# One turn of a ring of PSUM banks, and the first feature tile of a turned activation rounded straight from its bank, in a two-layer hybrid encoder trunk

## The chip, the cores and the metric

The kernel runs on one core of one Trainium2 chip, as one launch with all inputs in DRAM. The metric is the device time of one execution in microseconds, as the median of several runs; smaller is better. The core's engines are TensorE (PE in the profile; PEld is its weight load), VectorE (DVE), ScalarE (ACT), GpSimd (POOL) and SyncE (SP), which issues most DMAs.

## The reference, cut to what matters

Input and output are 512 tokens of 1024 features in float32. Two layers, each a mixer and a dense SwiGLU feed-forward part, each followed by a LayerNorm over a scaled residual:

```python
for layer in range(2):
    mix = even_mixer(x, ...) if layer % 2 == 0 else odd_mixer(x, ...)
    x = layer_norm(ALPHA * x + mix, ln1_g[layer], ln1_b[layer])
    x = layer_norm(ALPHA * x + (silu(x @ w_gate) * (x @ w_up)) @ w_down, ln2_g[layer], ln2_b[layer])
```

The even mixer is gated linear attention beside windowed softmax attention. The odd mixer is a gated DeltaNet, and its front part is what the change touches:

```python
h = x @ w_in
qkv, beta_l, a, gate = split_cols(h, (3072, 8, 8, 1024))
qkv = silu(causal_dwconv(qkv, conv_w))          # 4 taps along the tokens, per feature
q, k, v = split_cols(qkv, (1024, 1024, 1024))   # q and k are then L2-normalised per head of 128
```

After that, chunked delta-rule products per head, a gated RMSNorm and an output projection.

## The kernel before, in words

**Precision.** Dense products are made in three passes of 4-byte rounded operands. Each operand is split into a high part (rounded) and a low part (the original minus the high part), and a product is high x high, low x high and high x low (lines 1586 to 1588). ScalarE rounds each 1 MB block of weights to `w_hi` (line 776) and GpSimd subtracts to get `w_lo` (line 646). Weight blocks pass through two buffers.

**Banks.** PSUM has 8 banks of 128 x 512. Each engine writes its instructions out by hand, in its own order; `unit_plan()` assigns to every PSUM tile ("unit") a bank, by going through all units in TensorE's order with a ring of banks, and how many units had this bank before. TensorE calls `fill(key)` before the first matmul of a unit, which waits until all units before it in this bank have been taken (`bank_taken`); `done` marks it full; readers call `full(engine, key)` before and `take` with the last reading instruction. VectorE and ScalarE drain their pipe in `full`. The ring changes at four keys:

```python
        if key == ("ba_fm",):
            ring, turn = list(range(6)), 0
        elif key == ("conv", CONV_ORDER[BLOCKS_AT]):
            ring, turn = list(range(4)), 0
        elif key == FILLERS[0, -1]:
            ring, turn = [0, 6, 7, 1, 2, 3, 4, 5], 0
```

Otherwise it is all eight banks in order. The key of the third branch is ("og", 0, 0).

**The convolution stage.** 24 units ("conv", n), one for each 128 features of q, k and v, in `CONV_ORDER` (i = 0 to 23; k first, then q, then v). Each is 24 matmuls of 512 columns. From i = 11 to 18 a set of 32 small Gram products (line 1896) follows each tile; it waits for the SiLU of an earlier tile. For each tile ScalarE scales the bank into an accumulator in `KH` (line 934), VectorE adds three shifted taps from the bank (line 1376, the last of which takes the bank), and ScalarE applies SiLU (line 929). There are two accumulators. From i = 12 (`BLOCKS_AT`) banks 4 and 5 are kept for blocks of a triangular system and 6 and 7 for Gram products, so the tiles have the ring of four. ScalarE writes these blocks to DRAM after tile 11, reads them back re-ordered after tile 12 (line 981) and copies them into banks 4 and 5 after tile 13 (line 987). VectorE solves the system by rows r = 1 to 31 (lines 1352 and 1354), spread over tiles 13 to 22 in between the taps, with a cost that grows with r squared. After tile 23 TensorE goes on with the first half of ("og", 0, 0), a gate projection (12 matmuls), then Gram products, transposes of k, and the rest of the gate projections.

In the kernel before, the units' banks are: tile 11 bank 0; tiles 12 to 23 banks 0, 1, 2, 3, three times over; ("og", 0, 0) bank 0; the two transposes of k banks 1 and 2; ("og", 0, 1) bank 3.

**The turned x.** Three of the four LayerNorms (i = 1, 2, 3) are followed by a projection that needs x with features on partitions. `turn_x` transposes 4 token tiles x 8 feature tiles into eight units ("xT", i, k), one for each feature tile, all complete after the last token tile; eight units take all eight banks, and the two output units of the projection that follows get the banks of ("xT", i, 0) and ("xT", i, 1). Then, for k = 0 to 7: VectorE applies the norm's gain and bias from the bank into `f_ab[:, k % 4]` (line 1097) and takes the bank; ScalarE rounds it to `x_hi` (line 783); the low part `x_lo` is f_ab minus x_hi, made by VectorE for even k (line 1089, after f_ab of k + 1) and by GpSimd for odd k (line 653). f_ab has 4 slots. `fm_block` with `fresh` multiplies as the tiles come: for each k, four matmuls with the high part (two output units, high and low weights, lines 1620 and 1621), then two with the low part (line 1624).

Just before, ScalarE rounds the last weight block's two pieces and GpSimd is at its low part.

Of the kernel before, what the change touches and what calls it, by code (L numbers as in the profile page):

```python
# [35 lines left out]
ACT = mybir.ActivationFunctionType  # L36
AX = mybir.AxisListType.X

P = 128
# [3 lines left out]
KD = D // P  # L43
# [129 lines left out]
def unit_plan():  # L173

    u = []
    tiles = range(NT)

    def ln(i):
        u.extend(("xT", i, k) for k in range(KD))

    def ffn(layer):
        for f in range(0, KF, 2):
            u.extend([("gate", layer, f), ("gate", layer, f + 1), ("up", layer, f), ("up", layer, f + 1)])
        for half in range(2):
            u.extend(("down", layer, half, t) for t in tiles)

    u += [("sq", t) for t in tiles] + [("skv", t) for t in tiles] + [("const", 0), ("const", 1)]
    u += [("gq", 0), ("gq", 1), ("gk", 0), ("gk", 1), ("ga",)]
    for t in tiles:
        u += [("qT", t), ("kT", t)]  # L190
    u += [("a2", 0), ("a2", 1)] + [("gv", t) for t in tiles]
    for t in tiles:
        u += [("score", t, 0), ("score", t, 1), ("kd", t)] + EVEN_FILLERS[t]
        u += [("gattn", t), ("gstate", t, 0), ("gout", t), ("gstate", t, 1), ("probT", t, 0), ("probT", t, 1)]
        if t:
            u += [("oT", 0, t - 1, 0), ("oT", 0, t - 1, 1)]
        u += [("sout", t)]
    u += TAIL_FILLERS[0] + [("oT", 0, NT - 1, 0), ("oT", 0, NT - 1, 1)] + LAST_FILLERS[0]
    u += [("mix", 0, half, t) for half in range(2) for t in tiles if ("mix", 0, half, t) not in FILLED]
    ln(1)  # L200
    ffn(0)
    ln(2)
    for i, n in enumerate(CONV_ORDER):
        u.append(("conv", n))
        if i == 1:
            u.append(("ba_fm",))
        if i == 2:
            u.append(("ba",))
        if i == DECAY_AT:
            u.append(("decay",))  # L210
        if i == GRAM_FROM:
            u += [("gr32", 0), ("gr32", 1)]
        if i == QGRAM_FROM:
            u += [("qg32", 0), ("qg32", 1)]
    for t in tiles:
        def filler(place):
            return [FILLERS[t, place]] if (t, place) in FILLERS else []

        def both(*names):
            return [(name, t, hg) for name in names for hg in range(2)]  # L220

        gram = [("gram", t, 32), ("gram", t, 64)]
        m1, ds = [("m1", t, 32)], [("ds", t, 32)]
        if t == 0:
            u += filler(-1) + gram + both("kTM") + filler(0) + both("vTM", "qk") + filler(1) + m1 + filler(2) + ds
        else:
            u += gram + both("kTM", "vTM") + m1 + both("qk") + ds + filler(1) + both("kS")
        u += [("m1", t, 64), ("tt", t)] + filler(3)
        u += [("oT", 1, t - 1, 0), ("oT", 1, t - 1, 1)] if t else []
        u += [("ds", t, 64)]  # L230
        u += both("o", "u") if t else both("u", "o")
        u += both("kv") if t < NT - 1 else []
    u += TAIL_FILLERS[1] + [("oT", 1, NT - 1, 0), ("oT", 1, NT - 1, 1)]
    u += [("mix", 1, half, t) for half in range(2) for t in tiles if ("mix", 1, half, t) not in FILLED]
    ln(3)
    ffn(1)
    held = {(name, j): 6 + j for name in ("gr32", "qg32") for j in range(2)}
    uses, slots, turn, ring = [0] * 8, {}, 0, list(range(8))
    for key in u:
        if key == ("ba_fm",):  # L240
            ring, turn = list(range(6)), 0
        elif key == ("conv", CONV_ORDER[BLOCKS_AT]):
            ring, turn = list(range(4)), 0
        elif key == FILLERS[0, -1]:
            ring, turn = [0, 6, 7, 1, 2, 3, 4, 5], 0
        elif key == TAIL_FILLERS[1][0]:
            free = [slots[k][0] for k in (("ds", NT - 1, 64), ("oT", 1, NT - 2, 0), ("oT", 1, NT - 2, 1))]
            ring, turn = free + [b for b in ring if b not in free], 0
        if key in held:
            b = held[key]  # L250
        else:
            b = ring[turn % len(ring)]
            turn += 1
        slots[key] = (b, uses[b])
        uses[b] += 1
    return slots


def trunk_kernel(nc, A, out):
# [8 lines left out]
    with ctx:  # L268
# [16 lines left out]
        x_hi = sb("x_hi", [P, KD, SEQ], F32R)  # L285
# [6 lines left out]
        lnc = sb("lnc", [P, 66])  # L292
# [140 lines left out]
        def bank(key):  # L433
            return banks[slot[key][0]]

        def full(e, key):


            if e is nc.vector or e is nc.scalar:
                e.drain()  # L440
            e.wait_ge(bank_full[slot[key][0]], slot[key][1] + 1)

        def taken(e, key):

            e.wait_ge(bank_taken[slot[key][0]], slot[key][1] + 1)
# [26 lines left out]
        def low_part_there(e, i, k):  # L472


            e.wait_ge(s[("x_lo_even", "x_lo_odd")[k % 2]], KD // 2 * i + k // 2 + 1)
# [281 lines left out]
        def _(act):  # L757
# [20 lines left out]

            def round_x(i):

                for k in range(KD):
                    taken(act, ("xT", i, k))
                    act.activation(x_hi[:, k, :], f_ab[:, k % 4, :], ACT.Copy).then_inc(s["x_hi_ready"], 1)

# [146 lines left out]
            for i, n in enumerate(CONV_ORDER):  # L931
# [3 lines left out]
                               scale=convw[:, 9 * KD + n:9 * KD + n + 1]).then_inc(s["conv_raw"], 1)  # L935
# [127 lines left out]
        def _(dve):  # L1063
# [19 lines left out]
            def round_x(i):  # L1083

                gcol = 32 * ((i + 1) % 2) + 8 * ((i - 1) // 2)

                def low(k):
                    dve.wait_ge(s["x_hi_ready"], KD * i + k + 1)
                    dve.tensor_tensor(x_lo[:, k, :], f_ab[:, k % 4, :], x_hi[:, k, :].bitcast(F32), ALU.subtract)\
                       .then_inc(s[("x_lo_even", "x_lo_odd")[k % 2]], 1)  # L1090

                for k in range(KD):
                    full(dve, ("xT", i, k))
                    if k >= 4:
                        low_part_there(dve, i, k - 4)
                    src = bank(("xT", i, k))[:, :]
                    take(dve.tensor_scalar(f_ab[:, k % 4, :], src, lnc[:, gcol + k:gcol + k + 1],
                                           lnc[:, gcol + 16 + k:gcol + 17 + k], ALU.mult, ALU.add), ("xT", i, k))
                    if k % 2:
                        low(k - 1)  # L1100

            def round_o(layer, t):

# [469 lines left out]
        def _(pe):  # L1573
# [7 lines left out]
            def done(ins, key):  # L1581
                ins.then_inc(bank_full[slot[key][0]], 1)
# [13 lines left out]
            def weights(b, kk, c0, width):  # L1596
                n = blocks[b][3]
                at_ = kk * n + c0
                return tuple(w[:, b % 2, at_:at_ + width] for w in (w_hi, w_lo))

            def xcols(k, cols):
                return x_hi[:, k, cols], x_lo[:, k, cols]
# [4 lines left out]
            ALL = slice(0, SEQ)  # L1607

            def fm_block(b, keys, fresh=None, width=P):


                steps = [(n, k) for n in range(len(keys)) for k in range(KD)]
                for k in range(KD) if fresh is not None else ():
                    weights_there(b, k)
                    pe.wait_ge(s["x_hi_ready"], KD * fresh + k + 1)
                    x = xcols(k, ALL)
                    for n in range(len(keys)):
                        ps = fill(keys[n]) if k == 0 else bank(keys[n])
                        w = weights(b, k, n * P, P)
                        pe.matmul(ps[:, :], w[0], x[0], start=k == 0, stop=False)  # L1620
                        pe.matmul(ps[:, :], w[1], x[0], start=False, stop=False)  # L1621
                    low_part_there(pe, fresh, k)
                    for n in range(len(keys)):
                        ins = pe.matmul(bank(keys[n])[:, :], weights(b, k, n * P, P)[0], x[1], start=False, stop=k == KD - 1)  # L1624
                        if k == KD - 1:
                            done(ins, keys[n])
                if fresh is not None:
                    return

                for n, k in steps:  # L1630
                    if n == 0:
                        weights_there(b, k)
                    ps = fill(keys[n]) if k == 0 else bank(keys[n])
                    ins = mm3(ps[:, :], weights(b, k, n * P, P), xcols(k, ALL), k == 0, k == KD - 1)
                    if k == KD - 1:
                        done(ins, keys[n])
# [453 lines left out]
```

## Time and profile before

| | |
|---|---|
| median of 3 runs | 1275.8 us (1275.25 to 1275.97) |
| the profiled execution, its own time | 1274.91 us |
| its span in the profile | 1273.1 us |
| TensorE busy, share of the span | 1250.2 us, 98% |
| VectorE, ScalarE, GpSimd busy | 464.7, 433.5, 597.3 us |
| mean granted clock of TensorE | 0.995 |

Times in timelines are microseconds from the span's start. A row gives start, duration, engine, line, operation, output and inputs, the count of merged instructions, and in brackets how long the engine stood idle before it and what ended the wait. A matmul of 512 columns is shown with 0.39 us, but the next one starts 0.23 us after it; the rate is read from starts. The granted clock is 1.00 at 2.4 GHz and 0.50 at 1.2 GHz.

### The profile page before, as it was taken

Reading aid. Unit: us, or ns where it says so; the run is one execution under the profiler, and the core shown is the slowest. Engines: PE = TensorE matmul, PEld = TensorE weight load, DVE = VectorE, ACT = ScalarE, POOL = GpSimd, SP = SyncE. Lnnn points to the kernel's source line nnn. Section 1 sums busy time; section 2 is a strip of 40 time slices with the busy share of each in tenths; the row PEclk is TensorE's granted clock in tenths of the full one; section 3 lists DMA queues with packets and bytes.
Section 4 is the critical chain, followed back from the end, with each engine's and each line's share of the span. In section 5 each row is a group of like instructions: output and inputs, shape, how many; then the busy total and the mean of one; then the engine's idle time right before and its main releaser. Section 6 shows DMA issues by size and latency. Waiting matters only on the chain.

```text
span 1273.1 us, 17131 instructions
## 1 busy us (share of the span) xinstructions
PE 1250.2 (98%) x7168; PEld 1024.9 (81%) x7168; DVE 464.7 (37%) x780; ACT 433.5 (34%) x601; POOL 597.3 (47%) x284
## 2 busy tenths in 40 slices
PE   9999999999999999999989999999999999999997
PEld 7878787888888888877767888997788888888885
DVE  5548946311011100026667955553621111010105
ACT  4174624222222221224544356452422222221111
POOL 4242245944444343537733446454694444435341
PEclk9999999999999999999989999999999999999999
DMA  9222051333332332233243332122233233324221
GB/s 312 94 67 67 3 161 52 119 99 99 99 99 82 101 132 83 99 100 80 72 133 96 98 102 92 26 68 99 66 100 105 93 100 99 99 83 142 74 99 66
DMA packets 105792, 122.97 MB, mean 97 GB/s; under 512 B 18674, under 2 KB 80308, under 8 KB 105716
## 3 DMA queue, kind: packets, MB, share of 16 engines
q1 hardware_dynamic: 98244, 118.56, 29.3%
q10 hardware_dynamic: 7472, 3.31, 1.0%
q8 instruction: 57, 0.93, 0.3%
q14 instruction: 19, 0.16, 0.0%
HBM read 117.93 MB, written 3.70 MB: 96 GB/s over the span
## 4 chain that ended last, share of the span: by engine, by line
PE 88%; DVE 8%; DVEq 1%; POOL 1%; issue 1%; ACT 1%; ACTq 0%; POOLq 0%
PE bank L1586 27%; PE bank L1587 26%; PE bank L1588 26%; PE bank L1944 3%; DVEq L440 1%; PE bank L1624 1%; PE bank L1620 1%; PE bank L1621 1%; DVE g_S L1282 1%; POOL w_lo L646 1%; DVE stats L1159 1%; DVE x_tm L1157 1%; PE bank L1645 1%; DVE x_tm L1130 1%; PE bank L2034 0%
## 5 line engine op out<-in xcount | busy, mean ns | idle before, releaser
L646 POOL TENSOR_TENSOR w_lo<-w_raw,w_hi 128x1024 fp32r<-128x1024 f32 (+1 forms) x200 | 470.2, 2375 | 540.9 <-ACT w_hi L776 540.8
L1586 PE MATMUL bank<-x_hi,w_hi 128*128 128x512 f32 x880 | 345.5, 393 | 5.4 <-DVE KH L1376 5.4
L1588 PE MATMUL bank<-x_hi,w_lo 128*128 128x512 f32 x880 | 343.4, 390 | 0.0
L1587 PE MATMUL bank<-x_lo,w_hi 128*128 128x512 f32 x880 | 343.4, 390 | 0.0
L776 ACT ACTIVATE w_hi<-w_raw 128x1024 fp32r<-128x1024 f32 (+1 forms) x200 | 196.3, 1032 | 216.1 <-issue 165.6
L1586 PEld LDWEIGHTS bank<-x_hi,w_hi 128*128 128x128 f32 x880 | 165.8, 188 | 40.9 <-DVE KH L1376 5.5
L1588 PEld LDWEIGHTS bank<-x_hi,w_lo 128*128 128x128 f32 x880 | 165.7, 188 | 34.8
L1587 PEld LDWEIGHTS bank<-x_lo,w_hi 128*128 128x128 f32 x880 | 165.8, 188 | 34.1
L1166 DVE TENSOR_TENSOR f_ab<-bank,f_ab 128x512 f32<-128x512 f32 x44 | 30.4, 691 | 363.3 <-PE bank L1588 363.3
L1587 PE MATMUL bank<-w_lo,h_hi 128*128 128x512 f32 x352 | 140.4, 399 | 0.0
L1586 PE MATMUL bank<-w_hi,h_hi 128*128 128x512 f32 x352 | 138.7, 394 | 0.0
L1588 PE MATMUL bank<-w_hi,h_lo 128*128 128x512 f32 x352 | 138.0, 392 | 0.0
L1586 PE MATMUL bank<-w_hi,x_hi 128*128 128x512 f32 (+1 forms) x320 | 124.8, 390 | 0.4 <-POOL w_lo L646 0.3
L1588 PE MATMUL bank<-w_hi,x_lo 128*128 128x512 f32 (+1 forms) x320 | 121.5, 380 | 0.0
L1587 PE MATMUL bank<-w_lo,x_hi 128*128 128x512 f32 (+1 forms) x320 | 121.4, 379 | 0.0
L1157 DVE SCALAR_TENSOR_TENSOR x_tm<-x_tm,bank 128x512 f32<-128x512 f32 x32 | 22.0, 687 | 250.7 <-PE bank L1588 248.9
L811 ACT ACTIVATE h_hi<-f_ab 128x512 fp32r<-128x512 f32 x44 | 27.8, 633 | 187.4 <-DVE f_ab L1166 187.4
L1586 PEld LDWEIGHTS bank<-w_hi,h_hi 128*128 128x128 f32 x352 | 66.1, 188 | 17.2
L1588 PEld LDWEIGHTS bank<-w_hi,h_lo 128*128 128x128 f32 x352 | 66.1, 188 | 15.7
L1587 PEld LDWEIGHTS bank<-w_lo,h_hi 128*128 128x128 f32 x352 | 66.1, 188 | 15.2
L806 ACT ACTIVATE f_ab<-bank 128x512 f32<-128x512 f32 x44 | 26.4, 600 | 142.8 <-PE bank L1588 140.5
L1586 PEld LDWEIGHTS bank<-w_hi,x_hi 128*128 128x128 f32 x320 | 60.2, 188 | 13.8 <-issue 1.6
(278 smaller groups left out, 1254.0 us busy)
## 6 DMA issues: line engine op xcount, KB each, us to landing
w_raw<-ffn_w_gate_dram SPq DMA_DIRECT2D x22, 1024.0 KB, 5.4
w_raw<-ffn_w_up_dram SPq DMA_DIRECT2D x22, 1024.0 KB, 5.3
w_raw<-ffn_w_down_dram SPq DMA_DIRECT2D x20, 1024.0 KB, 5.0
w_raw<-od_w_in_dram SPq DMA_DIRECT2D x16, 1024.0 KB, 5.7
w_raw<-ev_w_in_dram SPq DMA_DIRECT2D x8, 1024.0 KB, 6.3
w_raw<-ev_w_out_dram SPq DMA_DIRECT2D x4, 1024.0 KB, 5.0
w_raw<-od_w_out_dram SPq DMA_DIRECT2D x4, 1024.0 KB, 5.1
x_fm<-x_fm_dram SPq DMA_DIRECT2D x8, 256.0 KB, 6.6
```

The costliest lines, as they stand in the source:

```text
L440: e.drain()
L646: pool.tensor_tensor(w_lo[:, b % 2, c], w_raw[:, b % 2, c], w_hi[:, b % 2, c].bitcast(F32), ALU.subtract).then_inc(w_lo_ready, 1)
L776: act.activation(w_hi[:, i % 2, c], w_raw[:, i % 2, c], ACT.Copy).then_inc(w_hi_ready, 1)
L806: take(act.activation(f_ab[:, j, :], bank(("gate", layer, f + j))[:, :], ACT.Silu), ("gate", layer, f + j))
L811: act.activation(h_hi[:, f + j, :], f_ab[:, 2 + j, :], ACT.Copy).then_inc(s["h_hi_ready"], 1)
L1130: dve.tensor_scalar(x_tm[:, t, c], x_tm[:, t, c], mv[:, t, 0:1], rstd[:, t:t + 1], ALU.subtract, ALU.mult).then_inc(s["z_norm"], 1)
L1157: take(dve.scalar_tensor_tensor(cols, cols, ALPHA, bank(key)[:, :], ALU.mult, ALU.add), key)
L1166: take(dve.tensor_tensor(f_ab[:, 2 + f % 2, :], bank(("up", layer, f))[:, :], f_ab[:, f % 2, :], ALU.mult), ("up", layer, f))
L1586: pe.matmul(out_ap, st[0], mv_[0], start=start, stop=False)
L1587: pe.matmul(out_ap, st[0], mv_[1], start=False, stop=False)
L1588: return pe.matmul(out_ap, st[1], mv_[0], start=False, stop=stop)
L1944: return pe.matmul(o, a, b_, start=True, stop=True)
```

## The change

Three edits. The ring of four banks for tiles 12 to 23 starts at bank 1: tiles 12 to 23 get banks 1, 2, 3, 0, three times over. In the turned x, ScalarE makes the high part of feature tile 0 from the bank, with gain and bias in the same instruction; VectorE makes f_ab of tile 1 first, then that of tile 0 (after ScalarE's part), then its low part, and goes on as before from tile 2. In `fm_block`, the two matmuls with the low part of feature tile k come after the four with the high part of tile k + 1; the last two low parts come at the end.

```diff
         elif key == ("conv", CONV_ORDER[BLOCKS_AT]):
-            ring, turn = list(range(4)), 0
+            ring, turn = [1, 2, 3, 0], 0
...
             def round_x(i):
 
-                for k in range(KD):
+                gcol = 32 * ((i + 1) % 2) + 8 * ((i - 1) // 2)
+                full(act, ("xT", i, 0))
+                act.activation(x_hi[:, 0, :], bank(("xT", i, 0))[:, :], ACT.Identity, scale=lnc[:, gcol:gcol + 1],
+                               bias=lnc[:, gcol + 16:gcol + 17]).then_inc(s["x_hi_ready"], 1)
+                for k in range(1, KD):
                     taken(act, ("xT", i, k))
                     act.activation(x_hi[:, k, :], f_ab[:, k % 4, :], ACT.Copy).then_inc(s["x_hi_ready"], 1)
...
                 def low(k):
+                    taken(dve, ("xT", i, k))
                     dve.wait_ge(s["x_hi_ready"], KD * i + k + 1)
...
-                for k in range(KD):
+                for k in (1, 0, *range(2, KD)):
                     full(dve, ("xT", i, k))
+                    if k == 0:
+                        dve.wait_ge(s["x_hi_ready"], KD * i + 1)
...
-                    if k % 2:
-                        low(k - 1)
+                    if k == 0 or k % 2 and k > 1:
+                        low(k // 2 * 2)
...
-                    low_part_there(pe, fresh, k)
-                    for n in range(len(keys)):
-                        ins = pe.matmul(bank(keys[n])[:, :], weights(b, k, n * P, P)[0], x[1], start=False, stop=k == KD - 1)
-                        if k == KD - 1:
-                            done(ins, keys[n])
+                    for kl in [k - 1] * (k > 0) + [k] * (k == KD - 1):
+                        low_part_there(pe, fresh, kl)
+                        for n in range(len(keys)):
+                            ins = pe.matmul(bank(keys[n])[:, :], weights(b, kl, n * P, P)[0], xcols(kl, ALL)[1],
+                                            start=False, stop=kl == KD - 1)
+                            if kl == KD - 1:
+                                done(ins, keys[n])
```

## Rows read from the trace of the kernel before

**Rows 1.** The page's chain that ended last, shares of the span by engine
```profile
PE 88%; DVE 8%; DVEq 1%; POOL 1%; issue 1%; ACT 1%; ACTq 0%; POOLq 0%
```

**Rows 2.** Waits of TensorE, whole span: us in total, times, longest
```profile
PE bank L1586 <- DVE KH L1376: 5.4, 1, 5.4
PE bank L1620 <- ACT x_hi L783: 2.9, 3, 1.0
```

**Rows 3.** Timeline of TensorE around convolution tiles 11 to 13: start us, us, what
```profile
652.58 0.46 PE L1896 MATMUL bank<-qkv 128*32 128x32 f32 x32
658.45 0.79 PE L1586 MATMUL bank<-x_hi,w_hi 128*128 128x512 f32 x1 [5.42 <-DVE KH L1376]
...
666.54 0.46 PE L1896 MATMUL bank<-qkv 128*32 128x32 f32 x32
...
672.60 0.46 PE L1896 MATMUL bank<-qkv 128*32 128x32 f32 x32
```

**Rows 4.** Windows of one microsecond there; granted clock after the busy columns
```profile
656.00:657.00 1.00, 0.00 (x0) 0.00 (x0) 0.88 (x2) 0.97 (x2) 0.00 (x0) 0.89 0.20 69
663.00:664.00 1.00, 1.00 (x5) 0.81 (x4) 0.00 (x0) 0.00 (x0) 0.00 (x0) 0.69 0.55 58
```

**Rows 5.** Timeline of VectorE, tiles 10 and 11, 18 and 23
```profile
653.68 4.72 DVE L1376 SCALAR_TENSOR_TENSOR KH<-bank,convw,KH 128x511 f32<-128x511 f32 x6
...
703.86 2.32 DVE L1376 SCALAR_TENSOR_TENSOR KH<-bank,convw,KH 128x511 f32<-128x511 f32 x3 [1.18 <-ACT KH L934]
...
736.04 2.31 DVE L1376 SCALAR_TENSOR_TENSOR KH<-bank,convw,KH 128x511 f32<-128x511 f32 x3 [0.20 <-DVE OO L1354]
```

**Rows 6.** Timeline of ScalarE, weight pieces and eviction of tile 23
```profile
656.56 1.99 ACT L776 ACTIVATE w_hi<-w_raw 128x1024 fp32r<-128x1024 f32 x2
...
730.83 0.69 ACT L934 ACTIVATE KH<-bank,convw 128x512 f32<-128x512 f32 x1 [3.25 <-PE bank L1588]
```

**Rows 7.** Timeline of GpSimd, low weights for tiles 14 and 15
```profile
657.68 4.69 POOL L646 TENSOR_TENSOR w_lo<-w_raw,w_hi 128x1024 fp32r<-128x1024 f32 x2 [6.75 <-ACT w_hi L776]
```

**Rows 8.** DMA issues, 640 to 745 us: KB each, median us to landing
```profile
TT<-a_blocks ACTq DMA_DIRECT2D x4, 128.0 KB, 3.6
```

**Rows 9.** Timeline of TensorE, first matmul of ("og", 0, 0)
```profile
730.63 0.39 PE L1586 MATMUL bank<-w_hi,x_hi 128*128 128x512 f32 x1
```

**Rows 10.** Timeline of VectorE, turned x, i = 1
```profile
205.23 1.72 DVE L1097 TENSOR_SCALAR f_ab<-bank,lnc 128x512 f32<-128x512 f32 x2
206.86 1.27 DVE L1089 TENSOR_TENSOR x_lo<-f_ab,x_hi 128x512 fp32r<-128x512 f32 x1
208.22 1.72 DVE L1097 TENSOR_SCALAR f_ab<-bank,lnc 128x512 f32<-128x512 f32 x2
```

**Rows 11.** Line 1089 in the whole trace: ns min/median/max
```profile
L1089 DVE TENSOR_TENSOR x_lo<-f_ab,x_hi x12: 678/681/1271, 206.9 to 909.2; 128x512 fp32r<-128x512 f32 x12
```

**Rows 12.** Timeline of ScalarE, turned x, i = 1
```profile
203.19 1.99 ACT L776 ACTIVATE w_hi<-w_raw 128x1024 fp32r<-128x1024 f32 x2
206.07 0.63 ACT L783 ACTIVATE x_hi<-f_ab 128x512 fp32r<-128x512 f32 x1 [0.89 <-DVE f_ab L1097]
...
209.07 0.64 ACT L783 ACTIVATE x_hi<-f_ab 128x512 fp32r<-128x512 f32 x1 [1.46 <-DVE f_ab L1097]
...
216.12 1.28 ACT L806 ACT_TABLE_LOAD   x1
```

**Rows 13.** Timeline of GpSimd, turned x, i = 1
```profile
205.21 2.37 POOL L646 TENSOR_TENSOR w_lo<-w_raw,w_hi 128x1024 fp32r<-128x1024 f32 x1 [9.04 <-ACT w_hi L776]
207.69 1.58 POOL L653 TENSOR_TENSOR x_lo<-f_ab,x_hi 128x512 fp32r<-128x512 f32 x1
```

**Rows 14.** Timeline of TensorE, turned x, i = 1
```profile
206.80 0.47 PE L1620 MATMUL bank<-x_hi,w_hi 128*128 128x512 f32 x1 [0.96 <-ACT x_hi L783]
...
210.16 0.39 PE L1620 MATMUL bank<-x_hi,w_hi 128*128 128x512 f32 x1
...
218.33 0.39 PE L1586 MATMUL bank<-x_hi,w_hi 128*128 128x512 f32 x1
```

## Prediction, made before the changed kernel ran

> **What bounds the kernel now.** I read the page's chain first: TensorE holds 88% of it [rows 1], so time is won or lost only where TensorE stands still or runs at its lower clock. The list of TensorE's waits comes second [rows 2]: one wait of 5.4 us for a convolution's eviction, and three for the first high part of a turned x, 2.9 us together. The change aims at these two lines. Third, the timelines around both places: where the wait is, what its engine was busy with, and what is next behind it.
>
> **The ring's turn, first end.** Convolution tiles i = 11 and 12 both sit in bank 0, so tile 12 cannot start before VectorE has taken tile 11. VectorE is late there: its six taps run from 653.68 to 658.40 [rows 5], and TensorE starts at 658.45, after 5.42 us of idle [rows 3]. The granted clock is down as well: 0.89 in the microsecond from 656, 0.69 in that from 663 [rows 4], so it is at 0.5 (1.2 GHz, of 2.4) from 656.78 to 663.62, of which 5.17 us lie under matmuls. The price of both together comes from the small Gram products at line 1896: 652.58 to 666.54 is 13.96 us where a tile normally takes 672.60 - 666.54 = 6.06 us [rows 3]. That is 7.90 us: 658.45 - 652.97 = 5.48 us of wait (the small products end their turn 0.39 us after 652.58) and 2.42 us of slow clock.
>
> With the ring [1, 2, 3, 0], tile 12 goes to bank 1, last used by the decay product five tiles before, and starts at 652.97. Can everything else follow 7.90 us earlier? ScalarE is free at 658.55 and tile 12 would be full at 658.64; the low weights for tiles 14 and 15 are done at 662.37, needed at 664.70 [rows 6, 7]. VectorE is free at 658.40. The solver's blocks are read back by DMAs that ScalarE issues after evicting tile 12, at some 658.9 to 661.3 now, landing 3.6 us later [rows 8], and are first wanted after tile 13's eviction, at 665.9: 1 us to spare. So I let all of tiles 12 to 23 and the VectorE work between them move up by 7.90 us.
>
> **The ring's turn, other end.** Twelve tiles go round four banks three times. Before, the last (i = 23) sits in bank 3. After, it sits in bank 0, and the next product of TensorE, the first half of ("og", 0, 0), has bank 0 by the ring that starts there, which isn't turned. So that product must now wait until VectorE has taken tile 23. VectorE is the late engine here: ScalarE evicts tile 23 at 730.83, but VectorE's taps on it start at 736.04 and last 2.31 us [rows 6, 5], because solver rows lie before them; with the last idle of VectorE at 703.86 [rows 5], it works without a gap of note from there. In the kernel before nobody is held up, since bank 0 was taken long ago: TensorE goes on at 730.63 [rows 9].
>
> After: VectorE finishes tile 23 at 738.35 - 7.90 = 730.45; TensorE, done with tile 23 at 722.73, waits 7.8 us and starts ("og", 0, 0) at 730.50, by the 0.05 us of the first wait. That is 0.13 us before the old 730.63: the 7.90 us won are given back. The slow clock comes on top. The idle is longer than the one that brought the clock down in [rows 3, 4], so it falls again. At most the whole low stretch of 6.84 us lies under matmuls (loss 3.42 us), at least none of it (0); the first wait lost 2.42 us, which I take, as the nearest row. The old loss at tile 12 is already inside the 7.90. Behind the waiting product stand the Gram products, the transposes of k and v and the fillers; their partners on ScalarE, VectorE and GpSimd have moved up 7.9 us and TensorE did not wait for them before, so nothing absorbs the delay and nothing adds to it. **Ring: -0.13 + 2.42 = +2.3 us**, bounds -0.1 and +3.3.
>
> **The turned x, three times (i = 1, 2, 3; I show i = 1, the others repeat it).** Before: VectorE writes f_ab 0 and 1 from 205.23, 1.72 us for two [rows 10]; ScalarE rounds tile 0 at 206.07 to 206.70 [rows 12]; TensorE starts at 206.80 and comes to high pass 2 at 210.16 [rows 14]. After, ScalarE reads the bank itself. It is free of its weight pieces at 203.19 + 1.99 = 205.18 [rows 12]; from bank to SBUF with one per-partition operand takes it 0.69 us [rows 6], VectorE with two takes 0.86 (1.72 for two), so I take 0.75, between 0.69 and 0.86: high part 0 at 206.1, 0.6 us sooner.
>
> But TensorE does not start then. The bank of the first output tile is the bank of ("xT", i, 0) (eight turned tiles round eight banks, then the next key), and only VectorE's f_ab 0 releases it. That instruction now comes after f_ab 1 and waits for ScalarE: from 206.15 to 207.0. TensorE starts at 207.05, 0.25 us later than before. Its high passes 0 and 1 and low pass 0 are 10 matmuls: (218.33 - 210.16) / 36 = 0.227 us each [rows 14], and 0.1 us for the restart, to 209.4. Then high pass 2 needs f_ab 2. VectorE makes it after low part 0, and low part 0 is the odd one: 678 to 681 ns mostly, but 1271 ns at most [rows 11], here 206.86 to 208.13 [rows 10]. Beside it GpSimd's low weights run to 205.21 + 2.37 = 207.58, and GpSimd's own next piece takes 1.58 us [rows 13]. So low part 0 finishes 0.55 us after GpSimd lets go, whether it starts at 206.86 or now at 207.05. f_ab 2 still starts at 208.22, ScalarE's high part 2 is still ready at 209.07 + 0.64 = 209.71 [rows 10, 12].
>
> The page GPSIMD Engine Reference of the Trainium skill (section Specifications) says that GpSimd shares its SBUF interfaces with VectorE, in contention with VectorE instructions that have two SBUF inputs. By that rule low part 0 waits in both kernels, and the rows agree (1.27 beside 0.68 us); by it a turn loses the 0.15 us worked out below, without it a turn would win 0.26 us.
>
> So high pass 2 starts at 209.81 instead of 210.16. Before it, 12 matmuls were done and 36 remained; now 10 are done and 38 remain. 209.81 + 0.08 (restart) + 38 x 0.227 = 218.5, against 218.33: **+0.15 us each, +0.45 in all**. The later high parts come 0.5 to 0.9 us ahead of need and stay hidden. Bounds per turn: -0.26 if low part 0 took 0.68 us (then TensorE's own start at 207.05 rules: 48 x 0.227 + 0.1 = 218.07), +1.4 if it misses GpSimd's gap (rival below). The Identity function has no row. The Copy that it replaces runs without a table load, Silu behind it takes one of 1.28 us [rows 12]; I cost none and keep one as a rival. The Trainium skill's page ScalarE: Activation LUTs (section Table sets) says that identity is in every set, by which none is needed; no row here shows it. No DMA is moved, and GpSimd's low parts and its waits are the same.
>
> **Sum.** The profiled execution has 1274.91 us, a span of 1273.1 and 1.8 around it; the median of the runs is 1275.8, 0.9 above. +2.3 + 0.45 = +2.75: 1277.7 in the profile's terms, **1278.6 us** against the median. The order of the low passes moves no work: 48 matmuls of a fresh block stay 48.
>
> **Rivals.**
> - *The ring gives and nobody takes back* (faster). If VectorE took tile 23 before TensorE needed bank 0, the 7.90 us would stay: 1275.8 - 7.9 + 0.45 = 1268.4. It decides from the point where VectorE's end of tile 23 lies before 722.7, 7.8 us sooner than I have it. For it: GpSimd and ScalarE work move too and could shorten row work. Against it: between 703.86 and 738.35 VectorE shows no idle to be won. A part of it, 3 us, is likelier than all. 0.06.
> - *The clock does not fall, or is back at once*, in the second wait. Then -0.13 + 0.45: 1276.1. For it: nothing but that one wait is a single case. 0.14.
> - *Low part 0 misses the gap.* If it starts after 207.58, GpSimd's own low part goes first (1.3 us). The margin is 207.58 - 207.05 = 0.5 us; it decides if ScalarE's first part takes over 1.2 us, and a table load of 1.28 us [rows 12] would do that. Three times 1.3: 1275.8 + 2.3 + 0.45 + 3.9 = 1282.5. 0.09.
> - *The blocks come late.* The read-back lies beside a weight transfer; each microsecond past the 1 us to spare and past VectorE's small idles (1.2 us at 703.86) delays tile 23 and TensorE by as much: 1278.6 to 1280.6. 0.09.
> - *Nothing changes at tile 12* is excluded by the bank numbers.
>
> **How the numbers follow.** My forecast holds 0.62; its own range is 1277.5 to 1280.0, from a clock loss of 1.7 to 3.3 us and 0 to 0.3 us per turn. To leave out no more than 2 in 10, the low end reaches to 1276.6 towards the no-fall case, the high end to 1280.8 over the late blocks. 0.2% is 2.6 us, about what a measurement of this kernel can tell from no change, so the line runs at 1278.35, inside my forecast's range. Of the 0.62, 0.40 lie above it and 0.22 below; late blocks 0.07 above and 0.02 below, missed gap 0.09 above; no-fall 0.14 below. Slower 0.56, same 0.38, faster 0.06.
>
> **What would show it.** Right: no wait for KH at tile 12, and Gram products at line 1896 6.06 us apart throughout; one wait of 7 to 8 us of TensorE for KH in front of the first filler, released by VectorE's last tap; a granted clock of 0.5 there; in the turned x, TensorE released by f_ab instead of x_hi, a start 1.2 us after the transposes, low part 0 still near 1.2 us, and a short wait in front of high pass 2. Wrong: tile 23 taken early, or full clock behind the long wait, or a table load in front of the Identity.

## The result and the profile after

| | before | after |
|---|---|---|
| median of 9 runs each, same chip | 1275.8 us | 1279.31 us (1277.83 to 1280.55) |
| ratio after to before | | 1.0026, interval 1.0018 to 1.0035 |
| the profiled execution, its own time and span | 1274.91, 1273.1 us | 1280.55, 1278.4 us |

The changed kernel is slower by 3.5 us, against a forecast of 2.8. The profiled execution was the slowest of its nine; its span is 5.3 us longer.

The waits of TensorE in the kernel after (us in total, times, longest):

```profile
PE bank L1593 <- DVE KH L1383: 7.6, 1, 7.6
PE bank L1627 <- DVE f_ab L1104: 3.9, 3, 1.3
PE bank L1905 <- DVE GT L1430: 2.1, 2, 1.9
```

The wait of 5.4 us at tile 12 and the three for x_hi [rows 2] are gone; 7.6 us for the same line of VectorE, 3.9 us for f_ab and a new wait of 1.9 us stand in their place. The timeline of TensorE after, around tile 11 and at the end of the convolution:

```profile
655.85 0.33 PE L1905 MATMUL bank<-qkv 128*32 128x32 f32 x16 [1.93 <-DVE GT L1430]
...
656.62 0.50 PE L1593 MATMUL bank<-x_hi,w_hi 128*128 128x512 f32 x1
...
662.29 0.46 PE L1905 MATMUL bank<-qkv 128*32 128x32 f32 x32
...
668.35 0.46 PE L1905 MATMUL bank<-qkv 128*32 128x32 f32 x32
...
726.15 0.39 PE L1595 MATMUL bank<-x_hi,w_lo 128*128 128x512 f32 x1
734.16 0.80 PE L1593 MATMUL bank<-w_hi,x_hi 128*128 128x512 f32 x1 [7.63 <-DVE KH L1383]
734.76 0.63 PE L1594 MATMUL bank<-w_lo,x_hi 128*128 128x512 f32 x1
...
740.16 1.09 PE L1994 MATMUL bank<-eye,qkv 128*128 128x128 f32 x8
```

Tile 12 starts right behind the Gram products (656.62), and from 662.29 on these products come 6.06 us apart, as in [rows 3] only from 666.54 on. At the other end the first product of ("og", 0, 0) waits 7.63 us, and its first matmuls come 0.43 us apart instead of 0.23. The transposes of k, up to which the loss is measured below, stand in the kernel before at:

```profile
735.15 1.09 PE L1985 MATMUL bank<-eye,qkv 128*128 128x128 f32 x8
```

The windows of the kernel after there (the granted clock stands behind the five busy columns):

```profile
730.00:731.00 1.00, 0.00 (x0) 0.00 (x0) 0.97 (x2) 0.00 (x1) 1.00 (x2) 0.62 0.00 0
...
734.00:737.00 3.00, 2.84 (x7) 2.26 (x8) 2.87 (x6) 2.36 (x4) 2.26 (x2) 0.50 0.85 207
737.00:738.00 1.00, 1.00 (x6) 0.83 (x5) 0.72 (x3) 0.00 (x0) 0.00 (x0) 0.97 0.88 285
```

Through the idle stretch the clock falls to 0.50 (1.2 GHz, of 2.4) and is back at 737, 2.9 us into the matmuls. VectorE after, before tiles 10 and 11 and at tile 23:

```profile
646.06 1.30 DVE L1419 TENSOR_TENSOR EE<-EE,GU 128x512 f32<-128x512 f32 x2 [6.50 <-DMA GU<-dec_rows_out]
...
657.60 4.72 DVE L1383 SCALAR_TENSOR_TENSOR KH<-bank,convw,KH 128x511 f32<-128x511 f32 x6
...
730.44 1.16 DVE L1361 TENSOR_REDUCE OO<-SS 128x31 f32<-128x961 f32 x1
731.79 2.32 DVE L1383 SCALAR_TENSOR_TENSOR KH<-bank,convw,KH 128x511 f32<-128x511 f32 x3 [0.20 <-DVE OO L1361]
```

The last solver row (r = 31, 961 elements) ends at 731.6, the taps on tile 23 follow it, and 734.11 is where TensorE goes on. The first of these rows is the one that I had not foreseen: VectorE stood idle for 6.50 us until the decay rows, a small table that the kernel writes to DRAM and reads back re-ordered, had landed. In the kernel before that was 1.93 us:

```profile
640.22 1.29 DVE L1412 TENSOR_TENSOR EE<-EE,GU 128x512 f32<-128x512 f32 x2 [1.93 <-DMA GU<-dec_rows_out]
```

The issues of DMAs between 630 and 650 us (KB each, median us to landing) show the four transfers landing after 5.4 us in the kernel after and after 2.8 us before:

```profile
GU<-dec_rows_out ACTq DMA_DIRECT2D x4, 128.0 KB, 5.4
...
GU<-dec_rows_out ACTq DMA_DIRECT2D x4, 128.0 KB, 2.8
```

ScalarE's queue needs longer to issue the last two of them, 2.46 us in the kernel after and 0.91 before:

```profile
637.23 2.46 ACTq L969 DMA_DIRECT2D GU<-dec_rows_out  x2
...
635.96 0.91 ACTq L965 DMA_DIRECT2D GU<-dec_rows_out  x2
```

What VectorE does next moves with it: the six taps from 653.68 [rows 5] to 657.60, and GT, for which the Gram products of TensorE wait 1.93 us and, half way through, 0.17 us more. Up to the convolution the kernel after was 1.27 us late (the table load at 612.17). Tile 12 would so have started at 652.97 + 1.27 = 654.24; it starts 2.38 us after that.

The first turned x, in five timelines: TensorE before (the last transposes) and TensorE, VectorE, ScalarE and GpSimd after:

```profile
203.61 2.23 PE L1720 MATMUL bank<-eye,x_tm 128*128 128x128 f32 x16 [0.38 <-DVE x_tm L1130]
```

```profile
204.41 2.23 PE L1729 MATMUL bank<-eye,x_tm 128*128 128x128 f32 x16 [0.38 <-DVE x_tm L1137]
207.96 0.47 PE L1627 MATMUL bank<-x_hi,w_hi 128*128 128x512 f32 x1 [1.32 <-DVE f_ab L1104]
...
210.54 0.50 PE L1627 MATMUL bank<-x_hi,w_hi 128*128 128x512 f32 x1
...
219.40 0.39 PE L1593 MATMUL bank<-x_hi,w_hi 128*128 128x512 f32 x1
```

```profile
206.02 0.81 DVE L1104 TENSOR_SCALAR f_ab<-bank,lnc 128x512 f32<-128x512 f32 x1
207.00 0.81 DVE L1104 TENSOR_SCALAR f_ab<-bank,lnc 128x512 f32<-128x512 f32 x1 [0.17 <-ACT x_hi L783]
207.84 1.07 DVE L1094 TENSOR_TENSOR x_lo<-f_ab,x_hi 128x512 fp32r<-128x512 f32 x1
209.01 1.72 DVE L1104 TENSOR_SCALAR f_ab<-bank,lnc 128x512 f32<-128x512 f32 x2
```

```profile
206.06 0.78 ACT L783 ACTIVATE x_hi<-bank,lnc 128x512 fp32r<-128x512 f32 x1
```

```profile
206.01 2.36 POOL L646 TENSOR_TENSOR w_lo<-w_raw,w_hi 128x1024 fp32r<-128x1024 f32 x1 [9.05 <-ACT w_hi L776]
208.32 1.75 POOL L653 TENSOR_TENSOR x_lo<-f_ab,x_hi 128x512 fp32r<-128x512 f32 x1
```

From the last sixteen transposes to the first matmul behind the fresh block it is 219.40 - 204.41 = 14.99 us; before it was 14.72 (203.61 to 218.33). The other two turns have 14.98 and 14.92 against 14.78 and 14.69: +0.70 us in all. No table load stands in front of the Identity.

### The profile page after: what moved, and what is told of

Read it like the earlier page. It is cut to its first block, busy times and chain, and to the rows that moved or that the text cites. A ratio compares the mean times of both kernels' runs of the same rounds, so it can differ in the third digit from the quotient of the medians.

```text
span 1278.4 us, 17149 instructions
## 1 busy us (share of the span) xinstructions
PE 1250.6 (98%) x7168; PEld 1024.9 (80%) x7168; DVE 464.1 (36%) x780; ACT 433.9 (34%) x601; POOL 597.5 (47%) x284
## 4 chain that ended last, share of the span: by engine, by line
PE 85%; DVE 10%; POOL 1%; issue 1%; DVEq 1%; ACT 1%; DMA 1%; ACTq 0%; POOLq 0%
PE bank L1593 25%; PE bank L1594 25%; PE bank L1595 25%; PE bank L1953 3%; DVE KH L1383 1%; PE bank L1627 1%; PE bank L1632 1%; PE bank L1628 1%; DVEq L440 1%; DVE g_S L1289 1%; POOL w_lo L646 1%; DVE OO L1361 1%; DVE SS L1359 1%; DVE stats L1166 1%; DVE x_tm L1164 1%
```

## The experiments

I use four numbers of each profile. *Start* is how much later than in the first profile of before a fixed point ahead of all changed code comes (a table load of ScalarE at 149.71 us there). *Turns* is the sum of the three stretches, less before's 44.19 us. *Idle* is VectorE's idle time before the decay rows; they are called late where it is over 4 us, and in time where it is under 2.5. *Ring* is how much the shift against before grows between the table loads at 612.17 and 834.13 us there, that is, over the convolution's late tiles and the first gate projections.

| run | median us | start | turns | idle | ring |
|---|---|---|---|---|---|
| before | 1275.8 | 0 | 0 | 1.93 | 0 |
| after | 1279.31 | +0.78 | +0.70 | 6.50 | +3.76 |
| e1 ring alone | 1277.31 | +0.45 | 0 | 2.21 | +2.50 |
| e2 turned x alone | 1276.63 | +0.90 | +0.73 | 2.29 | +0.33 |
| e3 both rings | 1267.83 | +0.73 | -0.03 | 2.22 | -7.84 |
| e4 both rings, turned x | 1268.67 | +0.47 | +0.76 | 2.36 | -7.82 |
| e5 after, TensorE kept busy | 1277.0 | +0.48 | +0.67 | 5.46 | +1.40 |
| e6 after again | 1279.77 | +0.94 | +0.67 | 5.84 | +3.44 |
| e7 low parts two later | 1273.03 | +0.65 | +2.50 | 6.14 | -4.22 |
| e8 order of low passes | 1269.98 | +1.10 | +0.71 | 6.07 | -5.88 |
| e9 before again | 1276.15 | +0.13 | +0.04 | 2.04 | -0.28 |
| e10 e3 again | 1267.8 | +1.13 | 0 | 5.66 | -6.33 |
| e11 after again | 1279.95 | +0.49 | +0.64 | 4.76 | +2.66 |
| e12 e8 again | 1270.06 | +1.24 | +0.70 | 2.46 | -7.37 |

The kernel before, run beside them, had medians of 1275.75 (e1 to e4), 1275.98 (e5 to e8) and 1275.71 us (e9 to e12).

**e1, the ring alone.**

```diff
         elif key == ("conv", CONV_ORDER[BLOCKS_AT]):
-            ring, turn = list(range(4)), 0
+            ring, turn = [1, 2, 3, 0], 0
```

> Only the turn of the ring of four, the turned x as before. Theory A (the wait at tile 12 moves to the first gate projection and the clock falls in both): 2.3 to 3.3 us slower than before, 1278.1 to 1279.1; TensorE waits 7.6 to 7.9 us for KH in front of (og, 0, 0), granted clock 0.5 there. Theory B (the loss sits in the turned x, the ring is even): within 0.5 us of before. Theory C (a late read-back of the decay rows, seen in the profiled execution of the changed kernel as 6.5 us of idle VectorE before its first use, is a part of the loss): the profile shows VectorE idle 5 us or more there; if it shows about 2 us instead, as in the kernel before, lateness is a matter of the single execution.

Ratio 1.0013, interval 1.0004 to 1.0022: 1.6 us slower, where I had expected 2.3 to 3.3. In the profiled execution the decay rows were in time, the wait and the clock came as expected, and the ring lost 2.50 us. Why the median shows less is not found. TensorE's timeline in this run, the first product of ("og", 0, 0) and the transposes of k:

```profile
730.97 0.80 PE L1586 MATMUL bank<-w_hi,x_hi 128*128 128x512 f32 x1 [7.62 <-DVE KH L1376]
...
738.09 1.09 PE L1985 MATMUL bank<-eye,qkv 128*128 128x128 f32 x8
```

730.97 less this run's late start of 0.46 us is 730.51: -0.12 us against [rows 9], where I had -0.13. From there to the transposes it is 7.12 us; before it was 4.52 (730.63 to 735.15). So the slow clock (granted 0.50 from 731 to 736) costs 2.60 us, and the ring 2.5.

**e2, the turned x alone**: the changed kernel with the ring line put back.

> Only the edits of the turned x, the ring as before. Theory A (ScalarE's earlier high part is worth nothing, since f_ab 0 releases the bank and f_ab 2 still comes after low part 0): 0.5 to 0.8 us slower than before, 1276.3 to 1276.6, with 14.9 to 15.0 us from the last sixteen transposes to the end of the fresh block where before has 14.7 to 14.8. Theory B (the turned x carries the whole loss): 3 us slower.

Ratio 1.001, interval 1.0001 to 1.0019. That is 0.9 us slower, against the 0.5 to 0.8 expected; the turns lose 0.73 us. TensorE waits 5.4 us for KH at tile 12, as in [rows 2], and three times for f_ab, 4.0 us in all.

**e3 and e4, both rings turned**: the ring that begins with ("og", 0, 0) is relabelled in the same way (0, 1, 2, 3 become 1, 2, 3, 0), without the turned x (e3) and with it (e4).

```diff
         elif key == FILLERS[0, -1]:
-            ring, turn = [0, 6, 7, 1, 2, 3, 4, 5], 0
+            ring, turn = [1, 6, 7, 2, 3, 0, 4, 5], 0
```

> The ring of four starts at bank 1 as in the changed kernel, and the ring that follows is relabelled in the same way (banks 0, 1, 2, 3 become 1, 2, 3, 0), so that (og, 0, 0) has the bank of tile 20 and not of tile 23; turned x as before. Theory A (the 7.9 us are won at tile 12 and given back only through that one bank): 7.9 us faster than before, 1267.9, no wait of TensorE for KH at either place, no low clock. Rival D (VectorE, late with the taps and the solver's rows, holds TensorE up at the next thing it needs from it: transposes of v, scaled Grams): a wait of some us behind the Gram products and only 2 to 5 us won.

> The changed kernel with the following ring relabelled too, that is both rings and the edits of the turned x. Theory A: 0.5 to 0.8 us slower than the kernel with both rings and the old turned x, about 1268.5; the difference of these two is a second measure of the turned x. Theory B (turned x carries 3 us): about 1271.

Ratios 0.9941 (0.9928 to 0.9953) and 0.9944 (0.9931 to 0.9956); the medians, 1267.83 and 1268.67 us, are those expected. TensorE in e3 at tile 12 and at the end of the convolution:

```profile
653.32 0.46 PE L1896 MATMUL bank<-qkv 128*32 128x32 f32 x32
653.70 0.50 PE L1586 MATMUL bank<-x_hi,w_hi 128*128 128x512 f32 x1
...
659.38 0.46 PE L1896 MATMUL bank<-qkv 128*32 128x32 f32 x32
...
723.24 0.39 PE L1588 MATMUL bank<-x_hi,w_lo 128*128 128x512 f32 x1
723.46 0.39 PE L1586 MATMUL bank<-w_hi,x_hi 128*128 128x512 f32 x1
```

Neither wait is there, and the clock is 1.00 around both places. At the next table load behind the gate products (739.04 us in before) the shift has gone from +0.74 to -7.16: the 7.90 us of [rows 3] stay. With bank 1 for ("og", 0, 0), last taken by VectorE with tile 20, TensorE no longer asks for tile 23 there, although VectorE is as late with it as in e1; it ends 7.74 us after TensorE has gone on at 723.46:

```profile
728.88 2.32 DVE L1376 SCALAR_TENSOR_TENSOR KH<-bank,convw,KH 128x511 f32<-128x511 f32 x3 [0.20 <-DVE OO L1354]
```

So VectorE's lateness at the end of the convolution was never on the path by itself; the bank put it there.

**e5, TensorE kept busy in the wait**: 32 matmuls whose result nobody reads, into the bank of tile 20, ahead of ("og", 0, 0).

```diff
+                if t == 0:
+                    taken(pe, ("conv", CONV_ORDER[20]))
+                    for _ in range(32):
+                        pe.matmul(bank(("conv", CONV_ORDER[20]))[:, :], x_hi[:, 0, 0:P], x_hi[:, 0, :], start=True, stop=True)
                 filler(t, -1, 0, 4)
```

> The changed kernel with 32 extra matmuls of 512 columns (a result that nobody reads, into the bank of tile 20, already taken) in front of (og, 0, 0), 7.3 us of work inside the 7.7 us wait for tile 23. Theory A (beside the wait itself, the fall of the clock costs 1.4 to 2.6 us): no low clock around the first gate projection, 1.5 to 2.5 us faster than the changed kernel run beside it. Rival (the clock costs nothing of note, or the wait is longer than it need be for another reason): the same time as the changed kernel.

```profile
725.00 7.42 PE L1961 MATMUL bank<-x_hi 128*128 128x512 f32 x32
732.79 0.50 PE L1593 MATMUL bank<-w_hi,x_hi 128*128 128x512 f32 x1 [0.37 <-DVE KH L1383]
...
737.43 0.77 PE L1998 MATMUL bank<-eye,qkv 128*128 128x128 f32 x5
```

The clock stays at 1.00, and it is 4.64 us from the first gate product to the transposes. So beside the wait itself 4.64 - 4.52 = 0.1 us is lost here, and 1.5 to 2.6 us without the filling matmuls. The median, 1277.0 us, is 2.8 us below that of e6 beside it, somewhat more than the 1.5 to 2.5 expected. Between the two profiled executions lie 2.59 us: 1.76 of clock, 0.46 of start and 0.37 because the decay rows of e6 were later still.

**e6, the changed kernel again.**

> The changed kernel again, as the partner of the run before. Theory A: 2.5 us over before, give or take 0.7 (1.6 from the ring alone plus 0.9 from the turned x alone). The late read-back of the decay rows (6.5 us of idle VectorE in the profiled execution of the changed kernel) is a matter of the single execution: VectorE idle 2 us there this time. Rival (the two edits together bring the lateness): 6 us or so again, and 3.5 us over before.

Ratio 1.003, interval 1.0019 to 1.0042: 3.8 us slower. The expectation of 2.5 and of decay rows in time missed, and the rival came true, 3.5 us or more with 5.84 us of idle. The three turns took 15.02, 14.96 and 14.88 us, and the wait for GT was 1.26 us at its longest.

**e7, the low parts two tiles later** (on e4): VectorE makes f_ab 2 ahead of low part 0, and TensorE takes the low pass of tile k behind the high passes of k + 2.

```diff
-                    if k == 0 or k % 2 and k > 1:
+                    if k == 2:
+                        low(0)
+                    if k % 2 and k > 1:
                         low(k // 2 * 2)
...
-                    for kl in [k - 1] * (k > 0) + [k] * (k == KD - 1):
+                    for kl in [k - 2] * (k > 1) + [KD - 2, KD - 1] * (k == KD - 1):
```

> Both rings and the edits of the turned x, and then VectorE makes f_ab 2 before low part 0, and TensorE's passes with low parts come two feature tiles later instead of one. Theory A (high pass 2 waits for f_ab 2, which waits behind low part 0, which waits for GpSimd): the gate goes, and the block runs from TensorE's own start, 48 matmuls in 11 us: 14.4 us from the last sixteen transposes to the end of the fresh block instead of 14.9 to 15.0; 0.9 to 1.5 us faster than both rings with the turned x as changed (1268.7), 1267.2 to 1267.8. Rival (f_ab 3 or low part 0 is late next, as VectorE's chain as a whole is the bound): 14.7 us or more, no gain over the old turned x.

It missed: ratio 0.9974 (0.9964 to 0.9984), 4.4 us above e4. The first turn took 15.48 us, the other two 15.60 and 15.61. VectorE and TensorE there:

```profile
208.46 1.52 DVE L1094 TENSOR_TENSOR x_lo<-f_ab,x_hi 128x512 fp32r<-128x512 f32 x1
210.07 0.81 DVE L1104 TENSOR_SCALAR f_ab<-bank,lnc 128x512 f32<-128x512 f32 x1
```

```profile
211.60 0.50 PE L1629 MATMUL bank<-x_hi,w_hi 128*128 128x512 f32 x1 [0.41 <-ACT x_hi L787]
```

Low part 0 now falls beside GpSimd's own low part and takes 1.52 us, f_ab 3 is late by that, and high pass 3 waits. The gate has only moved one tile on: VectorE's chain sets the pace. This run also had the late decay rows, and here the clock fell behind the wait of 1.58 us for GT, some 1.8 us after TensorE had gone on. The windows of this run:

```profile
656.00:658.00 2.00, 1.40 (x36) 1.14 (x36) 2.00 (x4) 0.00 (x0) 0.00 (x0) 1.00 0.86 196
658.00:660.00 2.00, 2.00 (x7) 1.57 (x6) 1.84 (x4) 0.00 (x0) 0.00 (x0) 0.57 0.96 331
```

It shows in the ring column: -4.22, where e8 has -5.88 at nearly the same idle time of VectorE and no such fall. So of the 5.6 us between the profiled executions of e4 and e7 the turns explain only 1.74; 3.6 are in the ring column, from the late decay rows and this clock.

**e8, the order of the low passes alone** (on e3): of the turned x only the edit in `fm_block`.

> Both rings, VectorE and ScalarE as before in the turned x; only TensorE's passes with low parts come one feature tile later. Theory A: the start is the old one (206.8 in the old trace) and high pass 2 now waits for its high part: 14.9 us from the last sixteen transposes to the end, 0.1 to 0.2 us per turn lost, the same loss as with all edits; 1268.2. Rival (the loss comes from ScalarE's read of the bank and the later release of it): 14.7 us as before, 1267.8.

Ratio 0.995 (0.9938 to 0.9963). The turns lose 0.71 us, as with all three edits, and that part of the expectation holds. The time does not: 1269.98 us where I had 1268.2. The decay rows were late in this profile, which costs it 1.96 us in the ring column against e3.

**e9 to e12**: before, e3, after and e8 once more, on one chip, for the late decay rows.

> The kernel before, unchanged, profiled on this chip. Two theories of the late read-back (the decay rows that land in 5.4 us instead of 2.8, with VectorE idle 5.5 to 6.5 us before line 1419 instead of 1.9 before line 1412, and TensorE waiting 1.1 to 1.9 us for GT soon after). By the first it goes with the chip or the execution: where the other three kernels of this batch show it, this one shows it too, with VectorE idle 5 to 6.5 us before line 1412. By the second it goes with the kernel: this one shows about 2 us, whatever the others show. The time is 1275.8, within 0.5, by both.

> Both rings turned, the old turned x, once more. If the late read-back goes with the kernel, this one has none, as in its first profile (VectorE idle 2.2 us before the decay rows), and the time is 1267.8, within 0.5. If it goes with the chip, the idle time is 5 to 6.5 us where the others have it, and the time of the profiled execution is about 1269 to 1270.

> The changed kernel for the third time. By the kernel theory: VectorE idle 5.5 to 6.5 us before line 1419 in this profile too, and a median of 1279.3 to 1279.8. By the chip theory it follows the others of this batch: if none of them has the late read-back, this has about 2 us there, and the time is nearer 1277.8 to 1278.5 (1275.8 and the 1.3 to 2.3 of the ring and the 0.7 of the turned x).

> Both rings turned and only TensorE's order of the low passes, once more. By the kernel theory: late read-back again (idle about 6 us, a wait of 1.7 us for GT), 1270 within 0.6. By the chip theory: with the read-back in time it comes to 1267.8 and the 0.7 of the three turned x, 1268.5 within 0.5.

Ratios: 1.0003 (0.9994 to 1.0012), 0.9938 (0.9925 to 0.995), 1.0032 (1.0021 to 1.0044) and 0.9952 (0.9939 to 0.9964). Neither theory stands as it was put. On one chip e9 and e12 have the decay rows in time and e10 and e11 have them late, so it is not the chip; and e3 had them in time where its repetition has not, and the other way round for e8, so it is not the kernel alone. It varies from one execution to the next. That the kernel changes how often it happens is not excluded: the changed kernel had the rows late in each of its three profiles, the kernel before in neither of its two, and with one profile of a kernel per series the runs can't tell. VectorE in e10:

```profile
645.06 1.30 DVE L1412 TENSOR_TENSOR EE<-EE,GU 128x512 f32<-128x512 f32 x2 [5.66 <-DMA GU<-dec_rows_out]
```

TensorE then waits 1.10 us for GT. The time of the profiled execution of e10 was 1269.70 us, e3's 1267.83. The expectation for e12 at 1268.5 missed by 1.5 us although its profile has the decay rows in time: its median is e8's. Both medians lie 2.2 us above e3's, of which the turns explain 0.7. What makes up that rest is not found. Its profile has a start of 1.24 us and loses 0.5 us more between 748.97 and 772.11 us, but that is one execution.

## Why the prediction was right

The forecast was 1278.6 us with a range of 1276.6 to 1280.8; the three medians of the changed kernel are 1279.31, 1279.77 and 1279.95. Step by step:

- **First end of the ring: right.** 7.90 us were to be won at tile 12, and e3 keeps -7.90 us. ScalarE, GpSimd and the solver's blocks did follow.
- **Other end: right, in mechanism and size.** The start of ("og", 0, 0) was to move by -0.13 us; where the decay rows are in time (e1) it moves by -0.12. The wait was to be 7.8 us, and is 7.61 to 7.63 in the four profiles that have this pair of rings and no filling matmuls. e3 is the proof: with the next bank free the same lateness of VectorE costs nothing.
- **The clock: right as a mechanism; its size varies.** I took 2.42 us from the one row at hand, within 0 to 3.42. From the first gate product to the transposes it is 6.00 us (after), 6.40 (e6), 6.62 (e11) and 7.12 (e1) against 4.52, so the loss is 1.48, 1.88, 2.10 and 2.60 us. What differs is when the clock comes back: in the kernel after during the seventh matmul, in e1 behind all twelve of the first gate product. Of each loss 0.1 us is no clock (e5). The one row at hand was a draw of the same kind: from the start of tile 12 to the next Gram products, 8.09 us in before, it is 8.39 in e2 and 7.77 in e9.
- **The turned x: right in mechanism, mis-sized.** This is the term of the sum that was too small. The term was +0.15 us each, +0.45 in all; measured is +0.27, +0.20 and +0.23, +0.70 in all. High pass 2 was to start 6.20 us after the last transposes; it starts at 210.54 - 204.41 = 6.13 (before: 6.55). Behind it, I had 38 matmuls and one restart in 8.70 us; they take 219.40 - 210.54 = 8.86. (The lower bound's 218.07 should read 218.05.) Of the 0.16, 0.13 lies in the last 37 matmuls (from 210.87), which come 0.2305 us apart, not 0.227. TensorE's start was 0.36 us later, not 0.25, which changed nothing. e8 shows the reason in full: there TensorE starts as early as before, yet the turns lose the same 0.71 us, because high pass 2 is held by f_ab 2 and two matmuls fewer stand ahead of it.
- **Low part 0 made the gap**, in 1.07 us (I had about 1.1): 207.84 to 208.91, 0.54 us after GpSimd's piece ends at 208.37. In e7 it is 208.46 to 209.98, 0.55 us after the end of GpSimd's own low part (208.13 + 1.30). The page GPSIMD Engine Reference of the Trainium skill (section Specifications) names contention on the shared SBUF interfaces for VectorE instructions with two SBUF inputs. The traces agree: in all nine turns of before, after and e7 low part 0 ends 0.54 to 0.56 us behind the instruction of GpSimd that it meets, whether it takes 1.07, 1.27 or 1.52 us, and alone it takes 0.68.
- **The Identity from the bank took 0.78 us**, my estimate 0.75, and no table load. The page ScalarE: Activation LUTs of the Trainium skill (section Table sets) has identity in every set; this trace agrees.
- **Not foreseen: the decay rows that come late.** My rival was about the solver's blocks; it was an earlier read-back of the same kind, four transfers of 128 KB beside a weight transfer of 1 MB, that slipped. Nor does it reach TensorE where the rival had it, at tile 23: the wait there stays 7.61 to 7.63 us. It reaches TensorE before tile 12, through GT and the Gram products, and tile 12 starts late by 0 us in e1 (idle 2.21 us), 0.68 in e11 (4.76), 1.33 in e5 (5.46), 1.71 in e6 (5.84) and 2.38 in the kernel after (6.50). By as much ("og", 0, 0) is late: 0.67, 1.34, 1.71 and 2.39 us. With both rings turned it is the same: 1.55 us in e10 and 1.93 in e8, where the ring column is 1.51 and 1.96 above e3's. The first 2.2 us of extra idle cost TensorE nothing in any of the seven late profiles (2.15 to 2.21). Most of this can be seen in VectorE's rows: the kernel before has an idle of 0.45 us before the taps on tile 9 that the late ones fill, and one small instruction, which there ran beside GpSimd's low weights (646.17 to 650.93), runs without them in the kernel after:

```profile
649.04 1.94 DVE L1419 TENSOR_TENSOR beta<-beta,rk 128x32 f32<-128x32 f32 x1
...
654.70 0.19 DVE L1426 TENSOR_TENSOR beta<-beta,rk 128x32 f32<-128x32 f32 x1
```

For its profiled execution the sum closes: 0.78 of start, 0.70 of turns, -0.13 of the ring's two ends, 2.39 of the late decay rows and 1.48 of clock are 5.22 us, of a span 5.28 us longer. So that the forecast came as near as it did is in part luck: the clock cost 0.9 us less than I had, the turns 0.25 us more, and 2.4 us came from a wait that my sum had at nothing, in an execution at the slow end of its nine. For the medians it does so less well. e1 and e2 together lie 1.56 + 0.88 = 2.4 us above before, the changed kernel 3.5 to 4.2; their intervals reach each other, and how many executions of each kernel had late decay rows is not known. Whether the kernel before is hit by them as much stays open: both of its profiles have them in time. The ring part of +0.33 us in e2 is no sign of it: the six taps start there no later than in before (655.06 against 653.68 + 1.38), and the 0.30 us are the longer slow clock. As an estimate from the rows, a slip like that of the kernel after, which moved these taps by 2.65 us, would move tile 12 of the kernel before by as much, since it starts 0.05 us behind them.

The version to keep is e3: 1267.83 and 1267.8 us in two series, 0.6% below before. The turned x stays as it was.

## What to carry to other kernels

A turn of a ring moves a wait from where the ring begins to where it ends: go round to the next user of every bank, and ask which reader of that bank is the late one. Here one more line, which turned the following ring too, made a loss of 0.1% (e1) into a gain of 0.6% (e3).

When work is moved behind a gate that another engine sets, count what stays ahead of the gate: an order that starts no later can still end later, by just the matmuls that no longer fill the time before it.

## What the runs showed of the hardware that I had not expected

- The DMA read-back varies from one execution to the next in the same kernel: VectorE's idle before it is 2.22 us in e3 and 5.66 in its repetition, 6.07 and 2.46 in e8 and e12. The median of the four landings shows it poorly (2.8 and 3.2 us in e3 and e10, 3.7 to 5.4 in the changed kernel). The issue of the last two transfers on ScalarE's queue shows it in every profile: 0.91 or 0.92 us in all seven with the rows in time, 1.88 to 2.55 us in all seven with the rows late. What delays them is not found.
- The slow clock behind an idle stretch of one length (7.61 to 7.63 us) cost anything from 1.48 to 2.60 us, and in e7 the clock fell to 0.50 behind a wait of only 1.58 us. Behind one of 1.93 us in the kernel after it did not, so the length of the wait alone does not decide it in these traces.
- The 16 matmuls with which the kernel opens do not take one time. The timelines of after and of e12:

```profile
1.45 6.32 PE L1768 MATMUL bank<-warm 128*128 128x512 f32 x16 [1.45 <-DVE warm L1179]
...
1.45 6.77 PE L1761 MATMUL bank<-warm 128*128 128x512 f32 x16 [1.45 <-DVE warm L1172]
```

The first product behind them starts at 7.61 and 8.06 us, in before at 6.78. That is nearly all of the start column, 0 to 1.24 us, and it has nothing to do with the change; in the times it is a part of the spread of 2 to 3 us that most kernels here have.
